# Ten expert-weight slots instead of eleven, early loads cut by rows, and the expert loops of SyncE and TensorE rolled up

## The chip, the cores and the metric

The kernel runs on one core of a Trainium2 chip. The metric is the device time of one execution, in microseconds; the lower the better. TensorE (PE) multiplies, VectorE (DVE) and ScalarE (ACT) work elementwise, GpSimd (POOL) makes constants, and SyncE (SP) issues nearly all DMAs on one queue, which the core's 16 DMA engines work off in order.

## The reference, cut to what matters

One transformer-like layer on 256 tokens of width 1024, in float32: projections and two mixing branches, a cross attention over 256 memory rows, and then a mixture of 32 experts, four per token. All weights are read from HBM once. The experts are 384 MB (MiB) of the 450 that are read.

```python
def moe_ffn(u, w_router, b_router, w1, b1, w2, b2):
    logits = (xf @ w_router + b_router)
    top_vals, top_idx = lax.top_k(logits, TOP_K)      # TOP_K = 4 of 32 experts
    gates = jax.nn.softmax(top_vals, axis=-1)
    ...
    def expert_block(args):                            # w1[e]: 1024 x 2048, w2[e]: 1024 x 1024
        xb, e = args
        hgl = xb @ w1[e] + b1[e]
        glu = jnp.minimum(hgl[:, :D_EXPERT], SWIGLU_LIMIT)
        lin = jnp.clip(hgl[:, D_EXPERT:], -SWIGLU_LIMIT, SWIGLU_LIMIT)
        act = glu * jax.nn.sigmoid(SWIGLU_ALPHA * glu) * (lin + 1.0)
        return act @ w2[e] + b2[e]
```

## The kernel before

**Front stage (0 to about 440 us).** The dense layers are cut into 60 units of 256 weight columns, 1 MB each, in a fixed order (`xbc`, `z`, `q`, `k`, `v`, `gate`, `ssd`, `fox`, `ck` 0, `out` 0 to 3, `ck` 1 to 3, `cq` 0 to 3, `cv` 0 to 3, `co` 0 to 3; numbers 0 to 59, so `out` 3 is unit 44 and `cv` 0 is unit 52). SyncE loads unit u into one of two raw buffers (`load(u)`, line 328), as soon as unit u-2 is split; ACT makes the rounded high part (line 983) and DVE the low part (line 1268), each in two halves, into four half slots; PE then multiplies (lines 546 to 557). Each unit is 48 matmuls.

**Early expert loads.** An expert's weights are six chunks of 2 MB: four of the first matrix, two of the second. A chunk fills a slot of two pages, 16 KB in each of the 128 partitions. There are `SLOTS_W = 11` slots in the big tensor `arena`, at the pages in `W_AT`. The first eleven chunks are loaded during the front stage, by the helper `piece` (line 333), each as two DMAs of 1 MB: half of the columns (8 KB) of all 128 partitions. Eight pieces go between the unit loads 44 to 52 (line 362), two around unit 54 (lines 365 and 367), and twelve from unit 58 on (lines 372 to 386). The last two, chunk 10, wait for the sums of squares (`ms_psum`, line 384). Then come `b2` (the output biases, 32 rows of 4 KB) and `gfin`.

**Expert stage (from 459 us).** The routing sorts tokens into items of up to 64 rows; here there are 32 items, one for each expert. SyncE's program is written out: for each further chunk it waits until its slot has been read (`e_used`) and issues one 2 MB DMA of all 128 partitions (lines 392 to 396). PE's program is written out too: `item` (line 888) for each expert, with constant numbers in its waits; it multiplies with four chunks (line 898), adds the rows of the item before to the output sums (line 866, `scatter`), gathers the rows of the next (line 850), transposes, and multiplies with the last two chunks (line 925). DVE and ACT run the same stage in a loop over the items. If an expert had more than 64 tokens, a further loop would serve the additional items; with these inputs it isn't entered.

Of the kernel before, what the change touches and what calls it, by code (L numbers as in the profile page):

```python
# [19 lines left out]
P = 128  # L20
KT = D // P
TB = S // P
# [4 lines left out]
NE, TOPK = 32, 4  # L27
# [5 lines left out]
CHUNKS = 6  # L33
SLOTS_W = 11
# [10 lines left out]
def layer_program(nc, x, mem, norm_mix_g, w_in, conv_w, conv_b, dt_bias, a_log, d_skip, ssd_norm_g,  # L45
# [52 lines left out]
    with ExitStack() as ctx:  # L98
        def sb(name, shape, dt=f32):
            return ctx.enter_context(nc.sbuf_tensor(name, shape, dt))  # L100
# [5 lines left out]
        PAGE = 2048  # L106
# [3 lines left out]
        def page(n, count=PAGE, at=0):  # L110
            return arena[:, n * PAGE + at:n * PAGE + at + count]

        def tiles(ap, n):
            return ap.rearrange("p (c t) -> p c t", c=n)
# [38 lines left out]
        sq = tiles(page(21), KT)  # L153
        hT = tiles(page(22), KT)
        xtok = tiles(page(22), TB)
# [27 lines left out]
        W_AT = (0, 2, 4, 6, 8, 10, 23, 18, 14, 16, 20)  # L183
# [11 lines left out]
        c_d = sb("c_d", [P, 1])  # L195
# [4 lines left out]
        wrt = sb("wrt", [P, KT, NE])  # L200
# [15 lines left out]
        tab = sb("tab", [P, 25 * 64])  # L216
        table_at = iter(range(0, 25 * 64, 64))

        def table(n, rows=P):

            at = [next(table_at) for _ in range(n)][0]
            return tab[0:rows, at:at + 64 * n]
# [10 lines left out]
        v8, i8f = (tiles(ap, TB) for ap in (lambda t: (t[:, 0:16], t[:, 16:32]))(table(1)))  # L233
        b2 = tab[:, 0:16 * 64]
# [3 lines left out]
        sel = wrt[:, 0:4, :].rearrange("p k n -> p (k n)")  # L238
        i8 = sb("i8", [P, TB, 8], u32)
        smal = sb("smal", [P, TB, 4])  # L240
# [54 lines left out]
        ld_g = sem("ld_g")  # L295
        e_loaded = [sem(f"e_loaded{s}") for s in range(SLOTS_W)]
        e_used = sem("e_used")
# [18 lines left out]
        def e_slot(b):  # L316

            return page(W_AT[b], 2 * PAGE)

# [4 lines left out]
        def _(sp_):  # L324
# [8 lines left out]
            def piece(n, h):  # L333

                cols = slice(PAGE * h, PAGE * (h + 1))
                sp_.dma_start(e_slot(n)[:, cols], e_chunk(n // CHUNKS, n % CHUNKS)[:, cols]).then_inc(e_loaded[n], 16)
# [47 lines left out]
            sp_.wait_ge(ms_psum, 2)  # L384
            for h in range(2):
                piece(10, h)
            sp_.wait_ge(item_psum, 2)
            sp_.dma_start(b2[0:NE, :], b_eout[0]).then_inc(ld_b2, 16)
            sp_.wait_ge(b1_ready, 2)
            sp_.dma_start(gfin, norm_final_g.partition_broadcast(P)).then_inc(ld_g, 16)  # L390

            for n in range(CHUNKS * NE - SLOTS_W):

                at = n + SLOTS_W
                sp_.wait_ge(e_used, n + 2)
                sp_.dma_start(e_slot(at % SLOTS_W), e_chunk(at // CHUNKS, at % CHUNKS)).then_inc(e_loaded[at % SLOTS_W], 16)

            sp_.wait_ge(meta_ready, 1)
            n_items = sp_.value_load(meta[0:1, NI:NI + 1], min_val=NE, max_val=MAX_ITEMS)
            with sp_.If(n_items > NE):  # L400
                with sp_.Fori(NE, n_items) as i:
                    e = sp_.value_load(meta[0:1, bass.ds(i, 1)], min_val=0, max_val=NE - 1)
                    for s in range(CHUNKS):
                        sp_.wait_ge(e_used, CHUNKS * i + (s - 4))
                        sp_.dma_start(e_slot(s + 5), e_chunk(e, s)).then_inc(e_loaded[s + 5], 16)
# [80 lines left out]
        def _(pe):  # L486
# [442 lines left out]
            def expert(i):  # L929

                at = [CHUNKS * i + s for s in range(CHUNKS)]
                item(i, [a % SLOTS_W for a in at], [16 * (a // SLOTS_W + 2) for a in at])

            for i in range(NE // 2):
                expert(i)
# [4 lines left out]
            for i in range(NE // 2, NE):  # L940
                expert(i)
            with pe.If(n_items > NE):
                with pe.Fori(NE, n_items) as i:
                    item(i, range(5, 5 + CHUNKS), [16 * i - 16 * (NE - 19)] * CHUNKS)
# [713 lines left out]
```

## Time and profile before

| | |
|---|---|
| median of three runs | 1377.34 us (1377.24 to 1378.44) |
| the profiled execution's own time | 1377.24 us |
| its span, first to last instruction | 1375.4 us, so 1.8 us lie around it |
| PE / PE weight load / DVE / ACT / POOL busy | 95% / 53% / 31% / 27% / 3% |
| read from HBM | 469.19 MB, 342 GB/s over the span |

Busy shares are averages over stages with different limits. PE is nearly always busy by this measure, because its matmuls are pipelined; so which engine sets the pace has to be read stage by stage, from the chain that ended last, the waits, and the DMA engines' share in a window. In the windows below the columns after the length are the busy time of each engine, the granted PE clock (1.00 is full speed), the mean busy share of the 16 DMA engines and the rate that they moved.

### The profile page before, as it was taken

The numbers are of one execution on the slowest core, as the hardware profiler recorded it, in microseconds if no ns is written. First come the engines' busy times: TensorE is split into PE (matmuls) and PEld (weight loads), VectorE is DVE, ScalarE is ACT, GpSimd is POOL, SyncE is SP. The second block draws the span as 40 slices with busy tenths as digits, with TensorE's granted clock in tenths as the row PEclk, the third lists the DMA queues.
The fourth block names the chain that finished last, engine by engine and source line by source line (L and its number), as shares of the span: only waits on it lengthen the run. The fifth ranks groups of instructions, "written<-read, shape, count | busy, mean of one in ns | idle before, by whom it ended". The sixth has DMA issues, their size and how long they took to land.

```text
span 1375.4 us, 17490 instructions
## 1 busy us (share of the span) xinstructions
PE 1310.5 (95%) x7448; PEld 726.0 (53%) x7448; DVE 427.4 (31%) x810; ACT 364.7 (27%) x558; POOL 34.8 (3%) x57
## 2 busy tenths in 40 slices
PE   6999999999999999999999999999899998899997
PEld 6999999999999433333333333333233333233332
DVE  6765667576553311211111121111121111112111
ACT  5854455654433211111111111111111111111111
POOL 2001200001001000000000000000000000000000
PEclk9999999999999999999999999999999999999999
DMA  7555444359848899999999999999999999999994
GB/s 235 158 152 151 139 143 123 126 183 335 282 148 313 346 402 428 427 428 428 427 427 427 429 426 428 427 428 428 427 427 427 429 428 428 427 427 428 427 429 207
DMA packets 97679, 471.33 MB, mean 343 GB/s; under 512 B 8348, under 2 KB 69928, under 8 KB 71624
## 3 DMA queue, kind: packets, MB, share of 16 engines
q1 hardware_dynamic: 97376, 470.19, 85.2%
q8 instruction: 60, 0.98, 0.3%
q10 hardware_dynamic: 232, 0.07, 0.0%
q14 instruction: 11, 0.09, 0.0%
HBM read 469.19 MB, written 1.05 MB: 342 GB/s over the span
## 4 chain that ended last, share of the span: by engine, by line
PE 67%; DMA 30%; ACT 1%; DVE 1%; issue 0%; DVEq 0%; SPq 0%; ACTq 0%
DMA arena<-in_w_expert_in 30%; PE ps L898 17%; PE ps L925 10%; PE ps L555 7%; PE ps L556 7%; PE ps L557 7%; PE ps L850 3%; PE ps L866 3%; PE ps L546 1%; PE ps L548 1%; PE ps L547 1%; PE ps L858 1%; PE ps L874 1%; PE ps L911 1%; PE ps L907 1%; PE ps L759 1%
## 5 line engine op out<-in xcount | busy, mean ns | idle before, releaser
L898 PE MATMUL ps<-arena 128*64 128x512 f32 x2048 | 455.3, 596 | 43.0 <-DMA arena<-in_w_expert_in 42.6
L898 PEld LDWEIGHTS ps<-arena 128*64 128x64 f32 x2048 | 143.6, 137 | 349.0 <-issue 263.0
L1617 DVE TENSOR_SCALAR arena<-ps 128x512 f32<-128x512 f32 x32 | 22.1, 692 | 683.9 <-PE ps L898 683.9
L925 PE MATMUL ps<-arena 128*64 128x512 f32 x1024 | 226.8, 595 | 0.0
L555 PE MATMUL ps<-A_hi,w_hi 128*128 128x256 f32 x576 | 166.5, 289 | 5.8 <-DVE A_lo L1235 4.5
L556 PE MATMUL ps<-A_lo,w_hi 128*128 128x256 f32 x576 | 163.5, 284 | 0.0
L557 PE MATMUL ps<-A_hi,w_lo 128*128 128x256 f32 x576 | 163.5, 284 | 0.0
L1268 DVE TENSOR_TENSOR w_lo<-w_raw,w_hi 128x1024 fp32r<-128x1024 f32 x120 | 142.7, 1231 | 58.7 <-ACT w_hi L983 58.3
L1199 ACT ACTIVATE arena<-arena 128x512 f32<-128x512 f32 x32 | 20.2, 630 | 460.9 <-DVE arena L1617 460.9
L925 PEld LDWEIGHTS ps<-arena 128*64 128x64 f32 x1024 | 70.7, 137 | 135.7 <-issue 135.7
L983 ACT ACTIVATE w_hi<-w_raw 128x1024 fp32r<-128x1024 f32 x120 | 120.1, 1048 | 24.0 <-DMA w_raw<-in_w_out 7.0
L555 PEld LDWEIGHTS ps<-A_hi,w_hi 128*128 128x128 f32 x576 | 110.9, 193 | 8.3 <-issue 6.9
L556 PEld LDWEIGHTS ps<-A_lo,w_hi 128*128 128x128 f32 x576 | 111.2, 193 | 0.1
L557 PEld LDWEIGHTS ps<-A_hi,w_lo 128*128 128x128 f32 x576 | 111.1, 193 | 0.0
L1206 ACT ACTIVATE arena<-ps 128x512 f32<-128x512 f32 x32 | 19.1, 597 | 243.7 <-PE ps L925 243.7
L866 PE MATMUL ps<-arena 64*128 64x512 f32 x264 | 65.6, 615 | 0.7 <-ACT arena L1206 0.7
L850 PE MATMUL ps<-arena,wrt 128*64 128x512 f32 x264 | 63.9, 605 | 0.2 <-DVE wrt L1585 0.2
L1593 DVE TENSOR_TENSOR arena<-ps,prm 128x512 f32<-128x512 f32 x33 | 22.8, 692 | 75.2 <-PE ps L858 75.2
L866 PEld LDWEIGHTS ps<-arena 64*128 64x128 f32 x264 | 22.7, 186 | 43.1 <-issue 41.5
L1192 ACT ACTIVATE arena<-ps 128x512 f32<-128x512 f32 x33 | 19.7, 597 | 82.5 <-PE ps L850 82.5
L1199 ACT ACT_TABLE_LOAD x32 | 41.1, 1283 | 0.9 <-issue 0.3
L850 PEld LDWEIGHTS ps<-arena,wrt 128*64 128x64 f32 x264 | 16.0, 136 | 43.5 <-issue 43.1
(305 smaller groups left out, 1342.9 us busy)
## 6 DMA issues: line engine op xcount, KB each, us to landing
arena<-in_w_expert_in SPq DMA_DIRECT2D x120, 2048.0 KB, 45.8
arena<-in_w_expert_out SPq DMA_DIRECT2D x61, 2048.0 KB, 43.6
w_raw<-in_w_in SPq DMA_DIRECT2D x32, 1024.0 KB, 5.5
arena<-in_w_expert_in SPq DMA_DIRECT2D x16, 1024.0 KB, 9.6
w_raw<-in_w_cross_kv SPq DMA_DIRECT2D x8, 1024.0 KB, 7.3
arena<-in_w_expert_out SPq DMA_DIRECT2D x6, 1024.0 KB, 9.2
w_raw<-in_w_ssd_branch SPq DMA_DIRECT2D x4, 1024.0 KB, 5.2
w_raw<-in_w_fox_branch SPq DMA_DIRECT2D x4, 1024.0 KB, 5.2
```

What stands on the lines that cost most here:

```text
L555: mm(o, w_hi[:, s, k, :], a_hi[:, k, :], start=(k == 0), stop=False)
L556: mm(o, w_hi[:, s, k, :], a_lo[:, k, :], start=False, stop=False)
L557: last = mm(o, w_lo[:, s, k, :], a_hi[:, k, :], start=False, stop=(k == KT - 1))
L850: last = mm(ps[64 * half:64 * (half + 1), 2, :], sel[:, 64 * tb:64 * (tb + 1)], xtok[:, tb, 512 * half:512 * (half + 1)], start=(tb == 0), ...
L866: last = mm(ps[:, 4 + 2 * tb + half, :], sgT[rows, tb * P:(tb + 1) * P], ys[rows, :], start=False, stop=bool(each), skip_group_check=True)
L898: last = mm(ps[64 * half:64 * (half + 1), b, :], xg_cols[:, 2 * (s % 2) + c, s // 2, :], w[:, at:at + 512], start=False, stop=(s == 3 and ...
L925: last = mm(ps[64 * half:64 * (half + 1), 3, :], at_cols[:, c, s - 4, :], w[:, at:at + 512], start=(s == 4 and c == 0), stop=(s == 5 and c ...
L983: A(w_hi[:, p % 4, :, :], raw_w[u % 2][:, :, j * P:(j + 1) * P], ACT.Copy).then_inc(w_hi_ready, 1)
L1199: A(sig, glu, ACT.Sigmoid, scale=ALPHA).then_inc(sig_ready, 1)
L1268: V_.tensor_tensor(w_lo[:, p % 4, :, :], raw_w[u % 2][:, :, j * P:(j + 1) * P], w_hi[:, p % 4, :, :].bitcast(f32), ALU.subtract).then_inc( ...
L1593: V_.tensor_tensor(xgT.rearrange("p (m a j) -> p m a j", m=4, a=2), ps[:, 2, :].rearrange("p (m a j) -> p m a j", m=4, a=2), prm[:, 136:14 ...
L1617: V_.tensor_scalar(glu, ps[:, 0, :], LIMIT, None, ALU.min).then_inc(glu_ready, 1)
```

## The change

It has four parts.

1. `SLOTS_W` is 10: the slot at page 20 is gone, chunk 10 isn't loaded early any more (the wait for `ms_psum` and its two pieces go), and chunk n is refilled into slot n mod 10. The routing tables move from a tensor of their own to page 20, `xtok` (the tokens by row) from page 22 to page 21, a few small tensors get their own place, and `c_d` grows from 1 column to 128.
2. `piece` cuts a chunk by rows: half of the partitions (64), with 16 KB in each, instead of half of the columns of 128 partitions.
3. SyncE's refills are a hardware loop (`Fori`) of 6 turns with 30 refills, and 2 refills after it. Source addresses and wait values come from registers.
4. PE's items are a loop of 3 turns with 5 items, then the 4 matmuls with `b2` (which came after 16 items and now come after 15), a loop of 3 turns with 5 items, and 2 items written out.

```diff
-SLOTS_W = 11
+SLOTS_W = 10
+ROUND = 5
...
+            xtok = tiles(page(21), TB)
-            xtok = tiles(page(22), TB)
...
-        W_AT = (0, 2, 4, 6, 8, 10, 23, 18, 14, 16, 20)
+        W_AT = (0, 2, 4, 6, 8, 10, 23, 18, 14, 16)
...
-        c_d = sb("c_d", [P, 1])
+        c_d = sb("c_d", [P, P])
...
-                cols = slice(PAGE * h, PAGE * (h + 1))
-                sp_.dma_start(e_slot(n)[:, cols], e_chunk(n // CHUNKS, n % CHUNKS)[:, cols]).then_inc(e_loaded[n], 16)
+                rows = slice(64 * h, 64 * (h + 1))
+                sp_.dma_start(e_slot(n)[rows, :], e_chunk(n // CHUNKS, n % CHUNKS)[rows, :]).then_inc(e_loaded[n], 16)
...
-            sp_.wait_ge(ms_psum, 2)
-            for h in range(2):
-                piece(10, h)
             sp_.wait_ge(item_psum, 2)
             sp_.dma_start(b2[0:NE, :], b_eout[0]).then_inc(ld_b2, 16)
+            def refill(n, r):
+                at = r + SLOTS_W
+                sp_.wait_ge(e_used, n + 2)
+                sp_.dma_start(e_slot(r % SLOTS_W), e_chunk(n_expert(n, r) + at // CHUNKS, at % CHUNKS)).then_inc(e_loaded[r % SLOTS_W], 16)
+            def n_expert(n, r):
+                return (n - r) // CHUNKS if isinstance(n, int) else ROUND * turn_
...
-            for n in range(CHUNKS * NE - SLOTS_W):
-                at = n + SLOTS_W
-                sp_.wait_ge(e_used, n + 2)
-                sp_.dma_start(e_slot(at % SLOTS_W), e_chunk(at // CHUNKS, at % CHUNKS)).then_inc(e_loaded[at % SLOTS_W], 16)
+            PER = CHUNKS * ROUND
+            TURNS = (CHUNKS * NE - SLOTS_W) // PER
+            with sp_.Fori(0, TURNS) as turn_:
+                for r in range(PER):
+                    refill(PER * turn_ + r, r)
+            for r in range(CHUNKS * NE - SLOTS_W - PER * TURNS):
+                refill(PER * TURNS + r, r)
...
-            def expert(i):
-                at = [CHUNKS * i + s for s in range(CHUNKS)]
-                item(i, [a % SLOTS_W for a in at], [16 * (a // SLOTS_W + 2) for a in at])
-            for i in range(NE // 2):
-                expert(i)
+            def turn(n, count):
+                for j in range(count):
+                    at = [CHUNKS * j + s for s in range(CHUNKS)]
+                    item(ROUND * n + j, [a % SLOTS_W for a in at], [16 * (3 * n + (a // SLOTS_W + 2)) for a in at])
+            FULL = NE // ROUND
+            EARLY = FULL // 2
+            with pe.Fori(0, EARLY) as n:
+                turn(n, ROUND)
...
-            for i in range(NE // 2, NE):
-                expert(i)
+            with pe.Fori(EARLY, FULL) as n:
+                turn(n, ROUND)
+            turn(FULL, NE - ROUND * FULL)
```

## Rows read from the trace of the kernel before

**Rows 1.** The page: busy tenths in 40 slices of the span.
```profile
PE   6999999999999999999999999999899998899997
...
DMA  7555444359848899999999999999999999999994
```
**Rows 2.** The chain that ended last: start us, length us, what.
```profile
459.07 13.95 PE ps L898 x64
...
485.87 13.73 PE ps L898 x64
...
1291.02 3.65 PE ps L898 x16
...
1304.11 45.59 DMA arena<-in_w_expert_in
1349.74 3.65 PE ps L898 x16
```
**Rows 3.** Waits, whole span: us in total, times, longest.
```profile
PE ps L898 <- DMA arena<-in_w_expert_in: 42.6, 37, 1.3
...
PEld ps L874 <- ACT arena L1204: 5.6, 32, 0.2
```
**Rows 4.** DMA queues and issues in 520 to 1340 us (median us to landing).
```profile
q8 instruction: 28, 0.46, 0.2%
...
arena<-in_w_expert_in SPq DMA_DIRECT2D x111, 2048.0 KB, 46.8
```
**Rows 5.** Windows around the start of the expert stage.
```profile
430.00:440.00 10.00, 10.00 (x75) 8.53 (x74) 0.98 (x2) 0.63 (x1) 2.27 (x3) 1.00 0.54 226
...
459.00:464.00 5.00, 4.93 (x24) 1.78 (x26) 0.96 (x5) 0.00 (x0) 0.00 (x0) 1.00 0.23 48
...
484.00:492.00 8.00, 8.00 (x40) 2.71 (x38) 0.00 (x0) 1.88 (x2) 0.00 (x0) 1.00 0.87 320
```
**Rows 6.** SyncE's issues in 452 to 493 us: start, length, what.
```profile
462.76 0.33 SPq L396 DMA_DIRECT2D arena<-in_w_expert_out  x1
...
489.34 1.63 SPq L396 DMA_DIRECT2D arena<-in_w_expert_out  x2
```
**Rows 7.** Windows in which unit loads and pieces alternate.
```profile
314.00:330.00 16.00, 16.00 (x136) 16.00 (x135) 8.80 (x9) 6.85 (x9) 5.02 (x3) 1.00 0.99 351
...
345.00:356.00 11.00, 11.00 (x94) 11.00 (x93) 7.63 (x9) 4.07 (x5) 0.00 (x0) 1.00 0.99 358
```
**Rows 8.** SyncE's issue of the loads of units 52 and 53.
```profile
359.98 6.12 SPq L331 DMA_DIRECT2D w_raw<-in_w_cross_kv  x2
```
**Rows 9.** Issues at 353.66 (a piece) and 359.98 (unit 52): us to landing.
```profile
arena<-in_w_expert_in SPq DMA_DIRECT2D x1, 1024.0 KB, 10.3
...
w_raw<-in_w_cross_kv SPq DMA_DIRECT2D x1, 1024.0 KB, 7.4
```
**Rows 10.** Timeline of ACT and DVE: the two halves of unit 52's split.
```profile
368.03 2.00 ACT L983 ACTIVATE w_hi<-w_raw 128x1024 fp32r<-128x1024 f32 x2
...
369.11 2.36 DVE L1268 TENSOR_TENSOR w_lo<-w_raw,w_hi 128x1024 fp32r<-128x1024 f32 x2 [3.40 <-ACT w_hi L983]
```
**Rows 11.** The chain that ended last: PE's piece ahead of unit 52.
```profile
373.25 1.73 PE ps L738 x8
```
**Rows 12.** Windows while pieces (128 partitions), then `b2` (32 partitions), move.
```profile
455.40:455.80 0.40, 0.40 (x5) 0.14 (x2) 0.38 (x2) 0.00 (x0) 0.00 (x0) 1.00 0.97 410
...
456.90:457.20 0.30, 0.30 (x3) 0.25 (x3) 0.00 (x0) 0.30 (x1) 0.00 (x0) 1.00 0.65 178
457.20:457.50 0.30, 0.30 (x3) 0.26 (x2) 0.00 (x0) 0.13 (x1) 0.00 (x0) 1.00 0.62 218
```
**Rows 13.** Timeline of POOL at the start, and PE's first instruction.
```profile
2.17 0.10 POOL L430 MEMSET c_d<- 128x1 f32 x1
...
3.36 0.20 POOL L438 MEMSET c_s<- 128x128 f32 x1
...
5.02 3.65 PE L500 MATMUL ps<-ident,arena 128*128 128x128 f32 x16 [5.02 <-DMA arena<-in_x]
```

More of the change, by code:

```diff
@@ L214, in layer_program @@
         rowf = sb("rowf", [P, 1])
-        tab = sb("tab", [P, 25 * 64])
-        table_at = iter(range(0, 25 * 64, 64))
+        table_at = iter(range(0, PAGE, 64))
         def table(n, rows=P):
             at = [next(table_at) for _ in range(n)][0]
-            return tab[0:rows, at:at + 64 * n]
+            return page(20, 64 * n, at)[0:rows, :]
         def by_block(ap):
@@ L232, in layer_program @@
         pe2, pb2 = table(1, NE), table(1, NE)
-        v8, i8f = (tiles(ap, TB) for ap in (lambda t: (t[:, 0:16], t[:, 16:32]))(table(1)))
-        b2 = tab[:, 0:16 * 64]
+        table(1)
+        b2 = page(20, 16 * 64)
         gtT, pe1 = table(4, NE), table(1, NE)
@@ L237, in layer_program @@
         igate = by_block(table(2))
-        sel = wrt[:, 0:4, :].rearrange("p k n -> p (k n)")
+        sel = table(2)
+        v8 = sb("v8", [P, TB, 8])
         i8 = sb("i8", [P, TB, 8], u32)
+        i8f = sb("i8f", [P, TB, 8])
         smal = sb("smal", [P, TB, 4])
@@ L404, in _ @@
                         sp_.wait_ge(e_used, CHUNKS * i + (s - 4))
-                        sp_.dma_start(e_slot(s + 5), e_chunk(e, s)).then_inc(e_loaded[s + 5], 16)
+                        sp_.dma_start(e_slot(s + 2), e_chunk(e, s)).then_inc(e_loaded[s + 2], 16)
             for tb in range(TB):
@@ L939, in _ @@
                    start=False, stop=False, skip_group_check=True)
-            for i in range(NE // 2, NE):
-                expert(i)
+            with pe.Fori(EARLY, FULL) as n:
+                turn(n, ROUND)
+            turn(FULL, NE - ROUND * FULL)
             with pe.If(n_items > NE):
                 with pe.Fori(NE, n_items) as i:
-                    item(i, range(5, 5 + CHUNKS), [16 * i - 16 * (NE - 19)] * CHUNKS)
+                    item(i, range(2, 2 + CHUNKS), [16 * i - 16 * (NE - 21)] * CHUNKS)
             pe.wait_ge(y_ready, n_items + 1)
```

## The prediction, made before the changed kernel was run

> **What bounds the kernel now.** I read the page's 40 slices first: from the 15th slice on, the DMA engines stand at 9 in every slice but the last, and PE nearly so [rows 1]. Two engines that both look full say only that the pace has to be read elsewhere. The chain of work decides: between the first two items it consists of PE pieces, 26.8 us from one first `L898` to the next [rows 2] (26.6 in the items after them), while in the last third it consists of DMA pieces of 45.6 us between short PE pieces, and one such round from 1291.0 to 1349.7 holds two items, 12 chunks [rows 2]: 58.7 / 12 = 4.89 us for a chunk of 2.10 MB, 29.4 us for an item. So PE could do an item in 26.6 us and gets one every 29.4 us; the whole stage has only 42.6 us of PE waiting for chunks, since its first half lives on the chunks loaded early [rows 3]. The DMA queue is deep: a chunk lands 46.8 us after its issue, more than nine chunks later [rows 4].
>
> Hence the rule for this kernel: once the refills begin, the end is the time at which the DMA engines start to run without a pause, plus the bytes left, at 4.89 us for a chunk. They don't run without a pause before: they are at 0.54 in 430 to 440 us, at 0.23 in 459 to 464, and at 0.87 in 484 to 492 [rows 5]. The first refill is issued at 462.8 [rows 6], and moves from about 464.4, a start-up of 1.7 us behind its issue. Between 484 and 492 there is a short hole, because the next issue comes only at 489.3 [rows 6].
>
> In the front stage the same question has another answer. In 314 to 356 us each unit load is followed by a piece, and the DMA engines are at 0.99 with 351 to 358 GB/s [rows 7]: 2.10 MB of load and piece take 5.9 us. PE does 136 matmuls in 16.0 us [rows 7], so a unit of 48 takes 5.65 us, and PE has no gap. The two are level: the loads keep up with nothing to spare but the units already split.
>
> **The change, part by part.**
>
> *One slot less.* Chunk 10 was loaded in time that was otherwise idle, since the engines fell idle right after it [rows 5]. Now it is the first refill, and 182 chunks are left instead of 181. Price: +4.9 us, in full, as long as DMA bounds the end. That the depth of the queue falls from nine chunks to eight costs nothing: it would matter only if the queue ran empty.
>
> *Pieces by rows.* This is the term that decides. The bytes are the same; the question is whether a transfer into 64 partitions moves as fast as one into 128. Lower bound: no difference, 2.45 us a piece (1.05 MB at the 428 GB/s of the stage). The nearest row is `b2`, a load into 32 partitions: while it moves, the rate is 178 and 218 GB/s at a share of 0.62 to 0.65, against 410 GB/s at 0.97 for the pieces just before [rows 12]. Part of that is the start and end of a small transfer. At 200 GB/s a piece takes 5.2 us, at half of 428 4.9 us. I take 4.9, so +2.45 for each of 20 pieces, 49 us of DMA time; where it lands is what counts.
>
> The Trainium skill speaks against this edit (SBUF — State Buffer, section on the DMA port swizzle, "why [64,N] ≈ [32,N]"): partitions 0 to 63 reach only 8 of the 16 DMA ports, its table has 196 GB/s for 64 partitions and 328 for 128 at 1 MiB, and two transfers to the two halves don't fuse. By it the sum is the one with the doubled piece; the `b2` windows agree as far as they go.
>
> (a) The eight pieces between loads 44 and 52. Each unit load is queued behind the piece before it. A load and a doubled piece take 7.9 us (a load of 2.95 us by itself, which is 1.05 MB at 356 GB/s) against PE's 5.65. In before, load 52 is issued at 359.98 and lands 7.4 us later, at 367.4 [rows 8, 9]; its split is done at 369.11 + 2.36 = 371.5 [rows 10]; PE comes for it at 373.25 + 1.73 = 375.0 [rows 11]. Slack 3.5 us. Walking the queue from load 44 (lands at about 319.0) in steps of 7.9 puts load 52 at 381.9, 14.5 later; less 3.5 leaves 11 us by which PE, then SyncE and all that follows come late. If no idle time inside the stretch helped, it would be 19.6 - 3.5 = 16. I take 11. If pieces cost nothing more, 0. Behind unit 52 PE is the bound, and gives nothing back. The two pieces around unit 54 fall into time in which the DMA engines are half idle (0.4 in the 12th slice of [rows 1]): nothing.
>
> (b) The ten pieces from unit 58 on: 24.5 us more, less the 4.9 of chunk 10, is 19.6. The idle time that takes them up: 0.46 of 10 us in 430 to 440 = 4.6; from 459 to 464.4 = about 5.2; 1.0 in 484 to 492 [rows 5]; another 1.5 to 4 in crumbs. What is left, 5 to 7 us, delays the first refill: it will wait in the queue behind pieces, not for its slot. I take 6. If pieces cost nothing more, 0. Chunks 0 to 9 are still in time for PE; the last is wanted after 500 us.
>
> *SyncE's loop.* Six turns of 30 refills; each refill gains register work, and each turn ends in a jump. An issue takes 0.33 us now [rows 6], a chunk 4.89 us, and eight chunks are queued: nothing below 4 us a refill shows. Queued behind a slow refill is only the next one. Cover gone (the first refill into an empty queue): some 0.5 us.
>
> *PE's loop.* Each of some 16 waits of an item now has its value in a register, and four times the program jumps back. PE has 29.4 - 26.6 = 2.8 us of slack in each item once DMA is the bound, so a jump that stalls a few us is caught up within two items. Over all 32 items the slack is smaller: from 459.1 to the end of the last item, some 16.5 us behind 1349.7 [rows 2], is 907 us, less 32 x 26.6 = 851, so 56 us or 1.8 an item, and 2.1 with the terms above (DMA then ends 21 us later, PE starts 11 later). Cost nothing; bounds: up to 2.1 us an item are free, what is above costs 32 times as much (a rival).
> It also has a gain. The program itself comes by DMA, 28 packets of 16 KB in 820 us, one for each item, at 0.2% of the 16 engines [rows 4]: 1.6 us. If five items stay on chip, two thirds go: -1. As a chunk has landed only when the slowest of the 16 engines is done, the gain could be larger; all 28 on one engine would be 28 x 16 KB at 26.8 GB/s = 17 us. I take -1.
>
> *The rest.* `c_d` with 128 columns costs 0.1 us more on POOL by the row of a like memset, and is done 2 us before PE's first instruction, which waits for `x` [rows 13]. Moved tables, `xtok` and `sel`: the same instructions. `b2`'s matmuls one item earlier: no change.
>
> **Sum:** 4.9 + 11 + 6 - 1 = +20.9 us. The profiled execution took 1377.24 us (span 1375.4 and 1.8 around it), 0.1 us below the median of the runs, so 1377.2 + 20.9 = 1398.
>
> **The rivals.**
>
> 1. *Row pieces are as fast as column pieces.* For it: rows of 16 KB are as long as those of the full chunks, and the low windows of `b2` may be only its short start. Then terms (a) and (b) are 0, and 4.9 - 1 gives 1381; halfway (3.7 us a piece) (a) is about 3, (b) 1, and it gives 1385.
> 2. *Faster: the program's own packets were what slowed the chunks.* If pieces cost nothing and the 28 packets sit mostly on the engine that ends last, the loop gives back up to two thirds of 17 = 11 us, and 4.9 - 11 = -6, 1371. It decides from 4.9 us on, about a third of its bound. Against it: the rate stays at 428 GB/s whatever slice is read.
> 3. *The change of PE's loop doesn't do what it says:* the program is fetched again after each jump. That costs the gain of 1 us, and stalls that the slack hides: 1399.
>    The Trainium skill (Runtime: NRT & Kernel Launch, section on instruction fetch) has it that a taken branch out of the loaded window stalls for the fetch of its target. No row of before has such a jump.
> 4. *PE becomes the bound.* It decides from 2.1 us an item on. 16 register waits at 0.19 us each would make 3: 470 + 32 x 29.6 = 1417, and 9 us of tail behind the last item give 1426. Against it: DVE and ACT run the same stage in loops with such waits, and PE's longest wait for them that shows is 5.6 us in 32 items [rows 3].
>
> **How the numbers follow.** Doubled pieces (with or without rival 3): 0.62, and by itself 1390 to 1403; rival 1 with its halfway case: 0.24, of which 0.06 end within 0.2% of before through a somewhat larger gain from the program; rival 4: 0.06; rival 2: 0.08. A difference of 0.2% (2.75 us) is what a measurement of this kernel can tell from none. Faster 0.08, the same 0.06, slower 0.86. The range leaves out rivals 2 and 4: 1380 to 1403.
>
> **What would show it.** Right: landings of the pieces in 314 to 356 some 5 us behind their loads instead of 2.5; ACT's line 983 waiting for `w_raw` of `cq` and `cv`, and gaps of PE before units 48 to 52; PE's first `L898` near 470; no hole in the DMA share from 430 on; chunks at 4.9 us to the end; fewer instruction packets. Wrong: pieces landing as before, the expert stage starting at 459, or PE's waits for chunks gone from the last third.

## The result, and the profile after

The changed kernel takes 1417.58 us (median of four runs, 1416.7 to 1417.95); the kernel before took 1377.89 us beside it (four runs, 1377.24 to 1381.0). The ratio is 1.0283, 95% interval 1.0265 to 1.0301. The forecast was 1398 with a range of 1380 to 1403: the direction was right, the size was half, and the time is outside the range. Three of these four runs of the kernel before lie at 1377.2 to 1378.4; in the larger sets below its medians are 1380.7 to 1381.1, and against those the changed kernel is 36.5 to 37 us slower.

The profiled execution of the changed kernel took 1416.29 us, 39.05 more than that of before. Lines have moved: the items' first product is `L909` (was 898), their last `L936`; ACT splits at line 999, DVE at 1284; SyncE loads units at line 333 and pieces at 338. First the page in 40 slices, as in [rows 1]:

```profile
PE   7999999998699999999999999999988999989997
...
DMA  7544534459985999999999999999999999999995
```

In [rows 1] PE stood at 9 in every slice from the 2nd to the 28th. Now the 10th and the 11th fall to 8 and 6 (318 to 389 us) while the DMA engines are at 9: PE is short of data there, and the DMA engines don't idle. The chain that ended last shows who took over (start us, length us, what); below it belongs to [rows 2] and [rows 11]:

```profile
320.00 12.61 DMA w_raw<-in_w_cross_kv
...
336.11 18.33 DMA w_raw<-in_w_cross_kv
...
357.94 17.34 DMA w_raw<-in_w_cross_q
...
378.78 16.96 DMA w_raw<-in_w_cross_q
395.76 1.06 ACT w_hi L999
...
405.71 1.73 PE ps L749 x8
...
491.61 13.96 PE ps L909 x64
...
518.40 13.73 PE ps L909 x64
...
1350.17 38.58 DMA arena<-in_w_expert_in
...
1388.79 3.65 PE ps L909 x16
```

Read it from the top. Between 320 and 396 us the chain consists of four unit loads of 12.6 to 18.3 us, tied together by a split each. The product that stood at 373.25 [rows 11] stands at 405.71, 32.5 us late; the first item at 491.61 against 459.07, also 32.5 late; two items are still 26.8 apart (518.40 - 491.61). The last chunk's product is at 1388.79 against 1349.74: 39.05 late. So five sixths of the distance between the two traces is there before unit 52 (3.1 us of it from a lower clock near 195 us, see the last section), nothing is gained or lost between 405 and 491, and the whole expert stage adds 6.5 us. The windows (length; busy time and count of PE, PEld, DVE, ACT, POOL; granted clock; DMA share; GB/s) show the two kinds of time:

```profile
314.00:330.00 16.00, 16.00 (x135) 16.00 (x135) 9.50 (x10) 5.05 (x6) 2.00 (x1) 1.00 0.90 235
330.00:345.00 15.00, 11.75 (x96) 11.26 (x94) 4.30 (x5) 5.57 (x7) 2.67 (x2) 1.00 1.03 224
345.00:356.00 11.00, 7.96 (x52) 7.76 (x52) 3.88 (x8) 2.68 (x4) 0.00 (x0) 0.84 1.07 223
356.00:372.00 16.00, 12.40 (x77) 12.26 (x78) 9.44 (x14) 4.76 (x7) 0.00 (x0) 0.79 1.06 217
...
484.00:492.00 8.00, 7.33 (x41) 4.54 (x41) 3.39 (x15) 2.25 (x3) 0.00 (x0) 1.00 1.02 216
...
500.00:510.00 10.00, 10.00 (x48) 3.53 (x44) 2.87 (x5) 1.23 (x3) 0.00 (x0) 1.00 0.97 346
510.00:520.00 10.00, 10.00 (x50) 3.84 (x51) 1.53 (x5) 2.37 (x4) 0.00 (x0) 1.00 1.01 429
```

The engines' share is 0.90 or more in all of these, but they move 216 to 235 GB/s while row pieces are in the queue and 429 once only whole chunks are; [rows 7] had 351 to 358 in the same place. A full DMA share says that the engines are occupied, not that they move much. PE does 96 matmuls in 15.0 us, where the pace before was 136 in 16.0 [rows 7]. ACT and PE wait for just these loads (us in total, times, longest):

```profile
PE ps L909 <- DMA arena<-in_w_expert_in: 47.0, 39, 1.8
...
ACT w_hi L999 <- DMA w_raw<-in_w_cross_q: 28.6, 4, 8.6
...
ACT w_hi L999 <- DMA w_raw<-in_w_cross_kv: 25.2, 5, 8.3
```

The issues of one pair in 346 to 356 us (count, KB each, us from issue to landing):

```profile
w_raw<-in_w_cross_q SPq DMA_DIRECT2D x1, 1024.0 KB, 18.6
...
arena<-in_w_expert_in SPq DMA_DIRECT2D x1, 1024.0 KB, 22.2
```

and of one pair of before, in 335 to 342 us:

```profile
w_raw<-in_w_cross_q SPq DMA_DIRECT2D x1, 1024.0 KB, 6.4
arena<-in_w_expert_in SPq DMA_DIRECT2D x1, 1024.0 KB, 8.8
```

Followed through all eight rounds by issue plus time to landing, a row piece lands 4.0 to 5.1 us behind its unit load (before 2.5 to 3.8), and the next unit load lands another 2.7 to 6.9 us behind the piece, 5.3 on the mean (before 2.9 to 3.6). Loads 44 to 52 land at 323.7, 332.6, 342.6, 354.5, 364.7, 375.3, 385.0, 395.8 and 402.5: a round is 9.85 us on the mean. The rounds aren't alike: the first seven take 10.3 on the mean, the last 6.7. Load 52, issued at 388.49, is the only one of them with a row piece ahead of it and none behind it, and it lands 2.7 us behind its piece, the last of the eight, issued at 379.20:

```profile
arena<-in_w_expert_in SPq DMA_DIRECT2D x1, 1024.0 KB, 20.6
...
w_raw<-in_w_cross_kv SPq DMA_DIRECT2D x1, 1024.0 KB, 14.0
```

### The profile page after: what moved, and what is told of

The parts are those of the page before. It is cut to its first block, busy times and chain, and to the rows that moved or that the text cites. A ratio compares the mean times of both kernels' runs of the same rounds, so it can differ in the third digit from the quotient of the medians.

```text
span 1414.5 us, 18128 instructions
## 1 busy us (share of the span) xinstructions
PE 1327.4 (94%) x7448; PEld 739.6 (52%) x7448; DVE 427.7 (30%) x810; ACT 364.4 (26%) x558; POOL 34.1 (2%) x57
## 4 chain that ended last, share of the span: by engine, by line
PE 62%; DMA 34%; DVE 1%; ACT 1%; issue 0%; ACTq 0%; DVEq 0%; SPq 0%
DMA arena<-in_w_expert_in 30%; PE ps L909 15%; PE ps L936 10%; PE ps L566 6%; PE ps L567 6%; PE ps L568 6%; PE ps L861 3%; PE ps L877 3%; DMA w_raw<-in_w_cross_q 2%; DMA w_raw<-in_w_cross_kv 2%; PE ps L557 1%; PE ps L559 1%; PE ps L558 1%; DVE w_lo L1284 1%; PE ps L869 1%; PE ps L885 1%
## 5 line engine op out<-in xcount | busy, mean ns | idle before, releaser
L909 PE MATMUL ps<-arena 128*64 128x512 f32 x2048 | 456.6, 597 | 47.6 <-DMA arena<-in_w_expert_in 47.0
L909 PEld LDWEIGHTS ps<-arena 128*64 128x64 f32 x2048 | 143.9, 137 | 355.3 <-issue 261.3
L936 PE MATMUL ps<-arena 128*64 128x512 f32 x1024 | 226.8, 595 | 0.0
L936 PEld LDWEIGHTS ps<-arena 128*64 128x64 f32 x1024 | 70.7, 137 | 135.7 <-issue 135.7
L999 ACT ACTIVATE w_hi<-w_raw 128x1024 fp32r<-128x1024 f32 x120 | 119.8, 1047 | 76.5 <-DMA w_raw<-in_w_cross_q 28.6
L1222 ACT ACTIVATE arena<-ps 128x512 f32<-128x512 f32 x32 | 19.1, 597 | 243.7 <-PE ps L936 243.7
L861 PE MATMUL ps<-arena 128*64 128x512 f32 x264 | 63.9, 605 | 0.2 <-DVE arena L1601 0.2
L566 PE MATMUL ps<-C_hi,w_hi 128*128 128x256 f32 x128 | 39.2, 306 | 11.4 <-DVE w_lo L1284 8.7
L566 PE MATMUL ps<-B_hi,w_hi 128*128 128x256 f32 x128 | 38.1, 298 | 3.4 <-DVE w_lo L1284 3.4
```

The lines of the kernel that those rows point to most:

```text
L566: mm(o, w_hi[:, s, k, :], a_hi[:, k, :], start=(k == 0), stop=False)
L861: last = mm(ps[64 * half:64 * (half + 1), 2, :], sel[:, 64 * tb:64 * (tb + 1)], xtok[:, tb, 512 * half:512 * (half + 1)], start=(tb == 0), ...
L909: last = mm(ps[64 * half:64 * (half + 1), b, :], xg_cols[:, 2 * (s % 2) + c, s // 2, :], w[:, at:at + 512], start=False, stop=(s == 3 and ...
L936: last = mm(ps[64 * half:64 * (half + 1), 3, :], at_cols[:, c, s - 4, :], w[:, at:at + 512], start=(s == 4 and c == 0), stop=(s == 5 and c ...
L999: A(w_hi[:, p % 4, :, :], raw_w[u % 2][:, :, j * P:(j + 1) * P], ACT.Copy).then_inc(w_hi_ready, 1)
```

## The experiments

In the diffs a minus line is the kernel that was started from. Ratios are to the kernel before, run on the same chip, with a 95% interval; "+n us" is the ratio less one, times that kernel's median.

### Each part by itself: e1 to e4

**e1_cols**: the changed kernel with its pieces cut by columns again.

```diff
-                rows = slice(64 * h, 64 * (h + 1))
-                sp_.dma_start(e_slot(n)[rows, :], e_chunk(n // CHUNKS, n % CHUNKS)[rows, :]).then_inc(e_loaded[n], 16)
+                cols = slice(PAGE * h, PAGE * (h + 1))
+                sp_.dma_start(e_slot(n)[:, cols], e_chunk(n // CHUNKS, n % CHUNKS)[:, cols]).then_inc(e_loaded[n], 16)
```

> The changed kernel with its early pieces cut by columns again (8 KB of all 128 partitions); ten slots and both loops stay. Theory (row pieces are slow, and they slow the unit loads between them): the front stage is as before, PE's first L909 near 459 to 460 us, the pieces land 2.5 us behind their loads, and the time is 1379 to 1383 us, the lost slot less what the rolled program gives back. Rival (the loops or the moved tables delay the front stage or the items): the first item still starts later than 465 us or the time stays over 1390.

**e2_rows**: the kernel before with only that edit, the other way round.

> The kernel before with nothing but the early pieces cut by rows (64 partitions, 16 KB each). Theory: the first item starts some 32 us later, near 491, PE's gaps in 330 to 400 us and the low rate of 215 to 225 GB/s are back, and the time is 1377 + 32 + 2 to 8 of pieces that are still in the queue when the refills begin: 1411 to 1418. Rival (loops or slot count take part in the delay): below 1400.

**e3_slots10**: the kernel before with ten slots, and nothing else.

```diff
-SLOTS_W = 11
+SLOTS_W = 10
...
-            sp_.wait_ge(ms_psum, 2)
-            for h in range(2):
-                piece(10, h)
```

> The kernel before with ten slots, chunk 10 as the first refill, programs written out and column pieces. Theory: +4.9 us, one chunk at the pace of the expert stage: 1382.2. Rival (the slot's chunk was hidden or the hole at 484 us grows): +0 to 2, or +7 and more.

**e4_stride**: the changed kernel with pieces of every second partition. Still 64 partitions with 16 KB in each, but spread over all 128.

```diff
-                rows = slice(64 * h, 64 * (h + 1))
+                rows = slice(h, P, 2)
```

> The changed kernel with each early piece on every second partition: still 64 partitions with 16 KB each, but spread over all 128. Theory (the slow thing is that 64 neighbouring partitions share half of the ways into SBUF): packets of 16 KB take 0.6 to 0.8 us, the stretch of 314 to 356 us moves over 330 GB/s, and the time is within 5 us of the version with column pieces, 1380 to 1386. Rival A (64 partitions, or 16 KB packets, are slow wherever they lie): as slow as the changed kernel, 1412 to 1420. Rival B (neighbours in pairs still collide): in between, 1390 to 1410.

| | median, us | ratio | interval |
|---|---|---|---|
| before, beside these | 1381.09 | | |
| e1_cols | 1382.64 | 1.0013 | 1.0004 to 1.0022 |
| e2_rows | 1424.10 | 1.0310 | 1.0287 to 1.0333 |
| e3_slots10 | 1383.69 | 1.0028 | 1.0018 to 1.0038 |
| e4_stride | 1382.14 | 1.0005 | 0.9995 to 1.0015 |

The cut of the pieces is nearly the whole of the loss. All else together (e1) costs 1.8 us, the slot alone (e3) 3.9, the cut alone (e2) 42.8, over its expected 1411 to 1418: it is 22 row pieces there, since chunk 10 is still loaded early, and its four runs lie between 1419 and 1428. And it isn't the number of partitions or the length of a packet, since e4 has both and is level with the kernel before; it is that the 64 partitions are neighbours. Windows of e1, then e2, then e4:

```profile
330.00:345.00 15.00, 15.00 (x128) 15.00 (x128) 8.95 (x15) 7.85 (x10) 1.26 (x2) 1.00 0.96 352
```

```profile
330.00:345.00 15.00, 10.95 (x86) 10.46 (x85) 6.07 (x7) 6.71 (x8) 2.68 (x2) 0.95 1.02 226
345.00:356.00 11.00, 9.36 (x71) 9.19 (x71) 5.64 (x11) 3.71 (x6) 0.00 (x0) 0.91 1.10 237
```

```profile
330.00:345.00 15.00, 15.00 (x129) 15.00 (x128) 8.32 (x13) 7.76 (x10) 3.00 (x2) 1.00 1.06 379
```

352 GB/s by columns, 226 by neighbouring rows, 379 by every second row (e6 below, by columns in this window, has 373), and PE is without a gap in the first and the last. The Trainium skill (SBUF — State Buffer, section on the DMA port swizzle) says why neighbours matter: which of the 16 ports a partition is written through depends on bits 2 to 4 and bit 6 of its number, so partitions 0 to 63 and 64 to 127 reach eight ports each, other ones. By that rule every second partition reaches all 16, and e4 agrees.

### Where the cut costs: e5, e6, e8

Of the kernel before, with the cut by neighbouring rows in some pieces only. **e5_first8**: those of chunks 0, 1, 2 and 6, the eight between loads 44 and 52.

```diff
             def piece(n, h):
+                if n in (0, 1, 2, 6):
+                    rows = slice(64 * h, 64 * (h + 1))
+                    sp_.dma_start(e_slot(n)[rows, :], e_chunk(n // CHUNKS, n % CHUNKS)[rows, :]).then_inc(e_loaded[n], 16)
+                    return
```

> The kernel before, with only the eight pieces between the loads of units 44 and 52 cut by rows; the twelve later and the two around unit 54 by columns. Theory (all of the front delay comes from these eight, since each makes itself and the unit load behind it slow): first item near 490 us, time 1377 + 32 = 1407 to 1413. Rival (the prediction's own size, loads keep their 2.95 us): +11, and the rest of the loss sits in the later pieces.

**e6_later**: all the others (`if n not in (0, 1, 2, 6)`).

> The kernel before, with the eight pieces between units 44 and 52 by columns and the fourteen others by rows. Theory (their cost is only what the idle time before the first refill doesn't take up): first item near 459 us and +4 to +9. By the prediction's term (b), corrected for the chunk that stays early, 12 pieces x 2.45 less 12 of idle time: +10 to +14. Rival (hidden in full): below +2.

**e8_before_stride**: all pieces by every second partition (`rows = slice(h, P, 2)`), as a version that could beat the kernel before.

> The kernel before with each early piece on every second partition (64 partitions, 16 KB each, spread over all 128), all else as it was. Theory (the spread pieces run at full rate, with half as many and longer packets): the same time or up to 2 us less, -0.15% to 0. Rival (the spread in the changed kernel only looked harmless because of other gains): +1 to +4 us.

With the kernel before at 1380.83: e5 1407.29, ratio 1.0189 (1.0174 to 1.0204), +26 us; e6 1396.80, 1.0120 (1.0105 to 1.0135), +16.6; e8 1380.76, 0.9998 (0.9988 to 1.0008). The two parts add up to 42.7, e2's 42.8. (e5's five runs spread from 1405.33 to 1415.31, and the profiled one is the slowest of them.) The front stretch, forecast at 11, costs 26. For the later pieces both numbers of the expectation, 4 to 9 and 10 to 14, were too low; the second is a slip in its sum, not in the rule behind it: twelve pieces by 2.45 are 29.4, less some 12 of idle time are 17, close to the 16.6 measured. Windows of e6:

```profile
440.00:459.00 19.00, 18.67 (x127) 14.98 (x127) 7.24 (x41) 7.26 (x12) 0.78 (x2) 1.00 1.01 216
...
470.00:484.00 14.00, 14.00 (x68) 5.38 (x66) 4.40 (x10) 2.07 (x4) 0.00 (x0) 1.00 0.98 210
484.00:500.00 16.00, 16.00 (x78) 5.32 (x76) 0.00 (x0) 1.88 (x2) 0.00 (x0) 1.00 1.01 407
```

The row pieces run on at 210 to 216 GB/s until about 484. This execution is 4.0 us behind that of before at its first item (463.06), so the refills would have started at 468.4, and the pieces run some 16 us past that. In the kernel before, 464 to 484 was time at 355 and 431 GB/s. No version here beats it: e8, e4 and e11 below are level with it.

### Why a round takes 9.9 us and not 7.9: e7, e9, e10, e13

The forecast had 4.9 for the piece and 2.95 for the load. The piece landed 4.6 us behind its load, near the forecast; what of the load? Four orders of the same eight row pieces (e5's edit is in each).

**e7_pairs**: the two halves of a chunk one behind the other, behind every second load, so that neighbours in the queue reach the two halves of the partitions.

```diff
-                if ahead:
+                if ahead and (u - unit("out", 3)) % 2:
                     piece(*ahead.pop(0))
+                    piece(*ahead.pop(0))
```

> As the version with eight row pieces, but the two halves of a chunk are issued back to back behind every second unit load, so that a load is queued next to a row piece half as often. If loads are slow because their packets run beside row pieces that lag on some of the engines, fewer neighbours make it faster: +18 to +26 instead of +32. If a row piece simply takes 4.9 us and a load 5.3 wherever they lie, or the loss is the fall of PE's clock, it stays at +30 to +36.

**e9_alone**: before each unit load from 45 on, SyncE waits until the piece before has landed (`sent` holds the pieces issued).

```diff
+                if sent:
+                    sp_.wait_ge(e_loaded[sent[-1][0]], 16 * (sent[-1][1] + 1))
```

> As the version with eight row pieces, but SyncE waits until the piece before has landed before it issues the next of the unit loads 45 to 52, so that no unit load shares the queue with an earlier row piece. What is open is why a unit load between row pieces takes 5 to 6 us instead of the 2.95 predicted. If its packets are slow because they run beside a row piece that lags on some of the engines, it now lands about 5 us after its issue (1.7 of start-up, 2.95, 0.5), and the round of load and piece takes some 10 us as before, now made of start-ups: +24 to +32. If a unit load is slow in this stretch for another reason (its rows of 1 KB, work of the other engines), it lands 7 us or more after its issue and the time goes over +36.

**e10_samehalf**: first halves of three chunks, then the second halves, so that pieces in a row reach the same half.

```diff
-            ahead = [(0, 0), (0, 1), (1, 0), (1, 1), (2, 0), (2, 1), (6, 0), (6, 1)]
+            ahead = [(0, 0), (1, 0), (2, 0), (0, 1), (1, 1), (2, 1), (6, 0), (6, 1)]
```

> As the version with eight row pieces, but in the order first halves of three chunks (partitions 0 to 63), second halves of the three, then the two of chunk 6, so that most neighbours in the queue go to the same half. If the two halves overlapped a little when they alternate, this is slower by 3 to 10 us than the 1407 of the version it comes from; if row pieces don't overlap with each other at all, it is the same within 2 us.

**e13_serial**: e9, and each piece also waits until its unit load has landed, so that nothing overlaps.

```diff
+                    sp_.wait_ge(w_loaded[u % 2], 16 * (u // 2 + 1))
```

> As the version in which a unit load waits for the piece before it, and now each of the eight row pieces also waits until the unit load before it has landed: nothing overlaps in the queue in this stretch. If unit loads are slow only beside row pieces, all loads 45 to 52 land 5.1 to 5.3 us after their issue (1.7 of start-up, 2.95, 0.5) instead of 5.6 to 6.5, and the pieces 6.5 to 7.2 us after theirs, a round of 12 us. If the stretch itself makes loads slow, they stay at 5.6 or more. The time is over 1420, since two start-ups now stand in each round.

| | median, us | before, us | ratio | interval |
|---|---|---|---|---|
| e7_pairs | 1402.82 | 1380.83 | 1.0165 | 1.0150 to 1.0179 |
| e9_alone | 1416.69 | 1380.95 | 1.0269 | 1.0253 to 1.0284 |
| e10_samehalf | 1412.72 | 1380.95 | 1.0236 | 1.0214 to 1.0258 |
| e13_serial | 1434.38 | 1380.69 | 1.0392 | 1.0368 to 1.0416 |

e13 separates the two. SyncE's queue in it (start us, length us, issue); each of these issues waited for the landing of the one above:

```profile
344.06 0.37 SPq L331 DMA_DIRECT2D w_raw<-in_w_cross_kv  x1
349.48 0.47 SPq L336 DMA_DIRECT2D arena<-in_w_expert_in  x1
356.76 0.37 SPq L331 DMA_DIRECT2D w_raw<-in_w_cross_kv  x1
```

A unit load takes 5.4 us from issue to the next issue, a row piece 7.3. Over the eight rounds it is 5.1 to 5.4 for the loads (load 45: 6.4), as for loads that stand alone in the kernel before (5.2), and 7.2 to 7.7 for the pieces, a little over what was expected. What e13 measures is these sums and their difference of about 2 us. If 2.95 of a load are its own, 2.4 are start-up, and 4.9 are left for the piece. So the row piece takes what the forecast took, and the unit load by itself, into all 128 partitions, is as fast as ever. In e9 only the piece behind overlaps the load; the timeline of SyncE's queue and of ACT, which starts when load 47 has landed:

```profile
346.53 0.38 SPq L331 DMA_DIRECT2D w_raw<-in_w_cross_kv  x1
...
356.98 0.38 SPq L331 DMA_DIRECT2D w_raw<-in_w_cross_q  x1
```

```profile
352.32 2.01 ACT L990 ACTIVATE w_hi<-w_raw 128x1024 fp32r<-128x1024 f32 x2 [6.91 <-DMA w_raw<-in_w_cross_kv]
```

The load lands 5.8 us after its issue, about half a us more than alone (5.6 to 6.5 in loads 45 to 51, between the 5 and the 7 of the two theories), and this round takes 10.45, the mean of the eight 10.67: close to 7.85 for load and piece plus 2.4 for a start-up in each round. In the changed kernel no round has such a start-up, since the next load is always queued before the piece has landed; and yet a round takes 9.85. As a time e9 doesn't settle this: at +37 it lies where the other theory had put it (over 36), and it is 11 above e5 by their medians, though e5's profiled execution has rounds of 10.6, as long as e9's.

The landings say more, when the loads are sorted by their neighbours in the queue:

- Row piece behind, none ahead (e9): 5.6 to 6.5 us after the issue, against 5.1 to 5.4 alone.
- Row piece ahead, none behind (load 52): 2.7 us behind the piece in the changed kernel, and 2.6 or 2.7 in e2, e5 and e10. It is the price of a load by itself.
- Row pieces on both sides (loads 45 to 51): 4.0 to 6.9 us behind the piece in the changed kernel, 5.7 on the mean, and 3.2 to 6.9 in e2, e5 and e10.

So the 2 us that the forecast lacks are time which a unit load loses when a row piece is queued behind it and another is ahead of it, directly or with a load between. A row piece ahead alone costs it nothing, and one behind it alone 0.4 to 1.6 us (e9, and load 44 of the changed kernel, which lands 6.7 us after its issue). e7, with loads in pairs, fits: its loads 46, 48, 50 and 52, directly behind row pieces and followed by a load, land 2.5 to 3.7 us after them, and its loads 47, 49 and 51, followed by a row piece, 4.4, 5.3 and 6.1 us after the load ahead. No run was made for this alone: it is read from where the loads land in five traces. e7 gets 268 GB/s where the changed kernel has 224:

```profile
330.00:345.00 15.00, 13.05 (x110) 12.85 (x110) 6.25 (x8) 5.42 (x8) 3.13 (x2) 1.00 1.07 268
```

It costs 23 us instead of 26, as was expected from half as many loads next to a piece. Two pieces back to back, into different halves, take 9.0 to 10.7 us in it, twice 4.9: they don't overlap by much. e10 costs 33, which its expectation put down to halves that overlap a little when they alternate; this isn't shown, since its profiled execution (1411.22, rounds of 10.1) is no slower than e5's (1415.31, 10.6). None comes near the 0 of e4. How the packets of a load and of a row piece hold each other up on the 16 engines isn't shown by these runs.

### The loops: e11, e12

Ten slots, and one loop only. **e11_peloop** has PE's loop of the change and SyncE's refills written out; **e12_sploop** has SyncE's loop and PE's items written out. e11's edit to e3, cut:

```diff
-            for i in range(NE // 2):
-                expert(i)
+            with pe.Fori(0, EARLY) as n:
+                turn(n, ROUND)
```

> Ten slots and column pieces with PE's loop alone; SyncE's refills stay written out. Theory (what the two loops give back comes from PE's program staying on chip: no more packets of program in the expert stage but on each loop's first turn): about 1.0013 of before, as the version with both loops, some 9 program packets in 520 to 1340 us instead of 28. Rival (SyncE's loop gives it): 1.0028 as with ten slots alone.

and e12's:

```diff
-            for n in range(CHUNKS * NE - SLOTS_W):
+            with sp_.Fori(0, TURNS) as turn_:
+                for r in range(PER):
+                    refill(PER * turn_ + r, r)
```

> Ten slots and column pieces with SyncE's loop alone; PE's program stays written out. Theory: the same as ten slots alone, 1.0028 of before within 0.001, and 28 program packets. Rival (register work in SyncE's loop delays the first refills): 1.0032 or more; or it is SyncE's loop that gives the gain: 1.0013.

With the kernel before at 1380.95: e11 1381.98, ratio 1.0005 (0.9995 to 1.0015); e12 1383.40, 1.0026 (1.0016 to 1.0035). e3, with neither, was at 1.0028. So SyncE's loop is worth nothing and PE's loop gains 0.0021 to 0.0023, some 3 us. Single runs of one kernel differ by 4 us, so 3 us between two medians is a coarse reading. The traces are sharper if the expert stage is taken by itself, from the first item's first product to the last chunk's product. In e3, then in e11:

```profile
462.81 13.95 PE ps L895 x64
...
1358.39 3.65 PE ps L895 x16
```

```profile
461.74 13.95 PE ps L896 x64
...
1354.52 3.65 PE ps L896 x16
```

This is 895.58 us in e3 and 892.78 in e11; 895.61 in e12; and 890.67 in the kernel before (459.07 to 1349.74 [rows 2]), 890.57 in e8. So the lost slot costs 4.9 us, one chunk as forecast, PE's loop gives 2.8 back, and SyncE's nothing. The packets of the program, 520 to 1340 us, in e11 and then in e12 (packets, MB, share):

```profile
q8 instruction: 9, 0.15, 0.1%
```

```profile
q8 instruction: 28, 0.46, 0.2%
```

28 as in [rows 4] against 9. In the changed kernel no such packet moves at all between 620 and 900 us, where the kernel before has 10: after its first turn the loop of five items runs from what is on the chip. In 520 to 1340 us the weights' queue moves 351.01 MB in e11 and 350.24 in e12, 0.77 more, and only 0.31 of that is the place of the missing packets. That the packets are what held the queue up is the nearest reading; no run takes them away without the loop. The Trainium skill (Runtime: NRT & Kernel Launch, section on instruction fetch) gives PE 128 KiB for instructions and also says that a taken branch out of a window of two 16 KiB pages stalls. At one packet of 16 KB an item, as in [rows 4], five items are 80 KB (an estimate), more than two pages and less than 128 KiB: here the first statement holds, and the traces disagree with the second.

### Can the stage start earlier? e14

**e14_halfrefill**: of the kernel before, the first refill in two halves by columns, the first of them issued when PE has read half of slot 0, to test the rule that the end is the start of uninterrupted DMA plus the bytes left.

```diff
+                if n == 0:
+                    for h in range(2):
+                        sp_.wait_ge(*((e_used, 2) if h else (half_used, 1)))
+                        cols = slice(PAGE * h, PAGE * (h + 1))
+                        sp_.dma_start(e_slot(0)[:, cols], e_chunk(at // CHUNKS, at % CHUNKS)[:, cols]).then_inc(e_loaded[0], 16)
+                    continue
```

> The kernel before, column pieces and eleven slots, with the first refill in two halves: the first half is issued when PE has read the first half of slot 0, 1.7 us earlier, into a queue that is idle from 459 to 464. If the end is the time at which the DMA engines start to run without a pause plus the bytes left, this gives back up to 1.7 us, 0.9988 of before. If the hole at 484 to 492 us swallows it, since the engines then run dry earlier there: no change. This rule is what the lost slot's +3.9 and the backlog of the later pieces rest on.

1381.02 against 1380.69, ratio 1.0007 (0.9995 to 1.0020). The profiled execution is 4.31 us behind that of before at its first item, before the edit can matter (463.38 against 459.07), so its times have to be read less 4.31. SyncE's refills in it, then the chain's first item and last chunk:

```profile
465.36 2.04 SPq L400 DMA_DIRECT2D arena<-in_w_expert_out  x2
470.51 16.60 SPq L403 DMA_DIRECT2D arena<-in_w_expert_in  x4
493.65 0.81 SPq L403 DMA_DIRECT2D arena<-in_w_expert_out  x2
```

```profile
463.38 13.96 PE ps L905 x64
...
1354.00 3.65 PE ps L905 x16
```

Less 4.31, the first issue stands at 461.05, 1.7 us before the 462.76 of before [rows 6]; the later ones stand at 466.20 and 489.34, exactly where they stood. The DMA engines moved 115 GB/s in the five us that had 48 [rows 5], and 373 in the next six, where before had

```profile
464.00:470.00 6.00, 6.00 (x32) 2.01 (x28) 0.00 (x0) 0.00 (x0) 0.00 (x0) 1.00 0.89 355
```

and then less: 407 against 431 over the next 14 us, and 311 against 320 in the 8 us with the hole. They started earlier and ran dry earlier, since further refills wait for PE to read its slots, and from the first item to the last chunk it takes 890.62 us against 890.67. Until about 492 us the refills go at the pace at which PE frees slots, so bytes moved earlier there gain nothing. The rule needs its start put at the last hole, not at the first refill.

## Why the prediction was wrong, step by step

**The term that failed** is (a), and in it the step "a load of 2.95 us by itself", which made a round of load and doubled piece 7.9 us. By itself it lands as fast as ever (e13), and with a row piece only ahead of it 2.7 us behind the piece. Between two row pieces, as seven of the eight loads were, it lands 4.0 to 6.9 us behind the piece, 5.7 on the mean, while the piece lands 4.6 behind its load. A round took 9.85 us on the mean, so eight of them 15.9 more than forecast (78.8 against 62.9). As a rate, 2.10 MB in 7.9 us would be 265 GB/s, and the queue moved 224 in 330 to 345 us. The forecast had both numbers (428 and half of it) and took each DMA for a piece of time of its own; that held for two pieces back to back (e7), not for a load between pieces.

**The walk with measured numbers.** Load 52 was to land at 381.9 and landed at 402.5, 20.6 later. Load 44 was to land at 319.0 and landed at 323.7: 4.7, of which 3.1 come from a lower granted clock near 195 us (last section) and aren't the change's; the other 1.6 are load 44's own wait beside the first row piece, which is issued right behind it. The rounds are the other 15.9. Against before, load 52 lands 35.1 later and unit 52's place in the chain is 32.5 later; the slack of 3.5 was right to 1 us. Without the 3.1 the front stretch cost 29.4 us in the profiled pair and 26 in e5 by its median, against 11 forecast.

**(b), the slot and the program** were forecast at 6 + 4.9 - 1 = 9.9 and came to 6.5 in the profiled pair (39.05 - 32.54). The slot alone measured 3.9 (2.5 to 5.2) by its ratio and 4.9 in the stage of its trace, against 4.9; PE's loop gained some 3 against 1; and (b)'s way of reckoning held in e6, at 16.6 against 17. Its idle time was read a little high: by its own rows 459 to 464.4 holds 4.3 us of it and not 5.2. From the single experiments the sum would be e5's 26, e6's 16.6 less the two times 4.9 of chunk 10, the 4.9 of its refill, less 3 for the loop: 35, where 39 to 40 were measured. Against the kernel before at its usual 1381 it would be 36.5 to 37, so most of that remainder is the spread of the kernel before; the rest is within the intervals of such ratios, and how it splits between front and expert stage isn't settled.

**What was to show it.** Pieces some 5 us behind their loads: yes (4.6). ACT waiting for `w_raw` of the cross projections: yes, 28.6 us for `cq` and 25.2 for the other one. Gaps of PE before units 48 to 52: yes, from 330 us on. First `L898` near 470: no, 491.6. No hole in the DMA share from 430 on: no, it was 0.32 in 430 to 440, since all had moved back by 30 us; from 484 to 520 it is 0.97 to 1.03. Chunks at 4.9 us to the end: yes, 58.7 us for 12 ([rows 2]: 58.7), so the DMA bound of the stage was read rightly, and the queue of eight is deep enough. Fewer instruction packets: yes, 9 for 28.

**The rivals.** Rival 1, row pieces as fast: no, although e4 shows it true for other 64 partitions. (Its halfway case is summed wrongly: by the walk of (a), steps of 6.65 us put load 52 4.8 later, less 3.5 is 1 and not 3.) Rival 2, a gain of 11 us from the program: the gain exists at 3 us, below the 4.9 from which it would have decided. Rival 3, PE's loop fetched again: no packets in 620 to 900 us. Rival 4, PE the bound by its register waits: no, PE still waits 47.0 us for chunks in the stage (42.6 in [rows 3]). The 5.6 us quoted there are the total of 32 waits of the weight loads; the longest is 0.2.

**The range** ended at 1403 because both ends of a piece's price were priced, and the unit load beside it had one price only. 224 GB/s for the whole queue was in reach: if the load too is priced at half rate, a round is 9.8 us, eight are 15 us more, and the sum is 1413.

## What to carry to other kernels

A slow DMA can slow the ones queued between it and the next slow one: price a mixture by the rate of its slow member, as the upper bound at least, and look at whose loads are tied to it, for here a cheap prefetch stood between loads that PE lived on. If an early load must be cut in two, cut by columns or by every second partition, never into neighbouring halves of the partitions. Read GB/s beside the DMA share, since a share of about 1.0 stood for 216 and for 429 GB/s in the same kernel. And before windows of two executions are compared, line them up at an instruction that the edit can't have moved: e14's and e6's stood 4 us apart from the kernel before.

## What the runs showed of the hardware that was not expected

- A load into all 128 partitions landed 2.6 or 2.7 us behind a transfer into 64 neighbouring partitions when no other such transfer was queued behind it, and 3.2 to 6.9 us when one was (the changed kernel, e2, e5, e10); the same 64 partitions' worth of data into every second partition cost nothing (ratio 1.0005 and 0.9998).
- A loop of PE over five items, some 80 KB of program by the packets, ran without fetching any, and with fewer program packets (9 for 28, 0.3 MB less) the stage was 2.8 us shorter, 0.2% of the time; the packets' own 0.3 MB would be 0.7 us at 428 GB/s.
- PE's granted clock fell from 1.00 to half (1.2 GHz of 2.4) for some us near 195 us, before any edit could matter, in 13 of the 16 profiled executions (one of each kernel; not in those of the kernel before, e8 and e9). In these windows of the changed kernel and then of the kernel before, PE did 79 and 101 matmuls:

```profile
192.00:204.00 12.00, 12.00 (x79) 12.00 (x78) 3.29 (x7) 5.15 (x10) 0.00 (x0) 0.72 0.41 128
```

```profile
192.00:204.00 12.00, 12.00 (x101) 11.68 (x100) 4.48 (x11) 7.63 (x14) 0.00 (x0) 1.00 0.54 162
```

  The same product stands at 205.85 us in the one and at 202.76 in the other, 3.1 us apart, and all that follows is shifted by it; single runs of the kernel before spread from 1377 to 1382 us. What sets it off is open. A pair of profiles has to be lined up behind such a place before their differences are read. The clock also fell while PE waited for loads in the changed kernel: to 0.84 and 0.79 in 345 to 372 us, and at its end matmuls of 0.12 us took 0.21, about 1.7 us of the loss.
